# Decay exponents of a chunked state-space mixer, made from differences of split running sums instead of a masked GpSimd product

### Which function is being tuned?

```python
adt = (dt * a)                          # per token and head
a_cs = jnp.cumsum(adt, axis=-1)         # running sum within a chunk
seg = a_cs[..., :, None] - a_cs[..., None, :]
lmat = jnp.exp(jnp.where(causal, seg, -jnp.inf))
cb = jnp.einsum('bclgn,bcsgn->bcgls', cc, bc)
y_diag = jnp.einsum('bcgels,bcsgep->bclgep', cb[:, :, :, None] * lmat, xdt)
...
y_off = jnp.einsum('bclgn,bcgepn,bcgel->bclgep', cc, prev_states, jnp.exp(a_cs))
y = (y_diag + y_off).reshape(bsz, seq, SSD_HEADS, SSD_HEAD_DIM) + xh * d_skip[:, None]
gated = (y * jax.nn.silu(z))
gated = rms_norm(gated, 1.0)
```

### Which lines change?

GpSimd no longer writes R. The running sums that TensorE makes already (`t_le` times `adt`) are kept once more without Exp, split by VectorE into a rounded part and a rest, with both signs, 4 x 32 columns for each chunk (`cums_in_parts`). In the chunk loop TensorE transposes one chunk's sums (128 x 128) into a bank of the same ring of three, ScalarE makes five 128 x 128 pieces of it by Identity with a scale and a bias per partition (`parts_of`: sums or ones in rows of 32), and TensorE makes each quarter of the exponents by one float32r matmul over 32 rows (128 x 512 out) in place of the float32 matmul over 128 rows. The float32r matmul that adds -1e30 stays, as does Exp. The ring's waits are listed ahead (`freed`), since the banks now also take the transposed sums. ScalarE does the pieces of chunks 0 and 1 ahead of the first Exp. `rows_of` makes the columns of scales and biases, once, in VectorE's queue just before the transposes.

```diff
@@ -2182,7 +2182,6 @@
                             .then_inc(sent[g], 16)
                 for g in range(2):
                     pool.wait_ge(sent[g], 32)
-                next_part.gpsimd(pool)
 
             @block.tensor
             def _(pe):
@@ -2984,7 +2983,8 @@
         self.parts = [rounded(nc, S, f"sj_part{i}", at, 2, self.CAP) for i, at in enumerate(places)]
         S.ss_ident = rounded(nc, S, "ss_ident", YY0 + 2048, P)
         S.ss_early = rounded(nc, S, "ss_early", YY0 + 2048 + 128, P)
-        self.R = A.view(XC0, SSD_H, P)
+        S.ss_cum_hi = rounded(nc, S, "ss_cum_hi", SM0 + 768, NT, SSD_H)
+        S.ss_cums, S.ss_pick = A.view(XC0, NT, 4, 32), A.view(M_SMALL + 280, 42)
         self.quarters = [3, 0, 1, 2]
         self.jobs = [(m, h) for m in range(10) for h in range(2)]
         self.s = semaphores(nc, S, ctx, "sj", "r0 r1 hi lo done free taps conv zero silu in_ act exped dve adt sums ea"
@@ -3096,7 +3096,7 @@
                                    start=True, stop=True)
                 mm.then_inc(s.sums, 1)
         pe.wait_ge(s.silu, 12)
-        pe.wait_ge(s.ea, 3)
+        pe.wait_ge(s.ea, 4)
         for n, (m, h) in enumerate(self.jobs):
             if n >= 4:
                 pe.wait_ge((s.fd, s.fa)[n % 2], (n - 4) // 2 + 1)
@@ -3164,21 +3164,40 @@
                 for n, dst in enumerate((V.ea, V.ds, V.et)):
                     nc.scalar.activation(dst, self.pt[:, 0, n * P:(n + 1) * P].rearrange("p (c h) -> p c h", h=SSD_H),
                                          ACT.Exp).then_inc(s.ea, 1)
+                nc.scalar.activation(V.e, self.pt[:, 0, 0:P].rearrange("p (c h) -> p c h", h=SSD_H), ACT.Copy)\
+                    .then_inc(s.ea, 1)
         for n, (m, h) in enumerate(self.jobs):
             if n % 2:
                 act.wait_ge(s.turned, n + 1)
                 nc.scalar.activation(self.place(m, h), self.ps_of(n), ACT.Copy).then_inc(s.fa, 1)
 
-    def gpsimd(self, pool):
-        s, S, V = self.s, self.S, self.V
-        pool.wait_ge(s.adt, 1)
-        pool.wait_ge(s.turned, 4)
-        pool.tensor_tensor(self.R, S.t_le.unsqueeze(1).broadcast_to([P, SSD_H, P]),
-                           V.adt[:, 0, :].unsqueeze(2).broadcast_to([P, SSD_H, P]), ALU.mult)
-
     def zero(self, dve):
         for j in range(4):
             self.nc.vector.memset(self.pads[j][:, 0:4], 0.0).then_inc(self.s.zero, 1)
+
+    def rows_of(self, step):
+
+        nc, S, s = self.nc, self.S, self.s
+        one = S.ss_pick[:, 0:32]
+        step(nc.vector.tensor_reduce(one, S.ident.rearrange("p (q j) -> p j q", q=4), AX, ALU.add))
+        nc.vector.tensor_tensor(S.ss_pick[:, 32:36], one[:, 0:4], one[:, 4:8], ALU.add)
+        nc.vector.tensor_tensor(S.ss_pick[:, 36:40], one[:, 8:12], one[:, 12:16], ALU.add)
+        nc.vector.tensor_reduce(S.ss_pick[:, 40:41], one[:, 8:16], AX, ALU.add)
+        nc.vector.tensor_reduce(S.ss_pick[:, 41:42], one[:, 0:8], AX, ALU.add)
+
+    def cums_in_parts(self, dve, step):
+
+        nc, S, s = self.nc, self.S, self.s
+        cum = self.V.e.rearrange("p c (q h) -> p c q h", h=4)
+        hi = S.ss_cum_hi[:, :, :].bitcast(F32).rearrange("p c (q h) -> p c q h", h=4)
+        to = lambda n: S.ss_cums[:, :, :, 4 * n:4 * n + 4]
+        dve.wait_ge(s.ea, 4)
+        nc.vector.tensor_copy(S.ss_cum_hi[:, :, :], self.V.e)
+        step(nc.vector.memset(S.ss_cums, 0.0))
+        nc.vector.tensor_copy(to(0), hi)
+        nc.vector.tensor_tensor(to(1), cum, hi, ALU.subtract)
+        nc.vector.tensor_scalar(to(2), hi, -1.0, None, ALU.mult)
+        nc.vector.tensor_tensor(to(3), hi, cum, ALU.subtract)
 
     def vector(self, dve):
         nc, S, s, V = self.nc, self.S, self.s, self.V
@@ -3217,7 +3236,10 @@
         dve.wait_ge(s.done, 2 * self.N_SC + 4 * NT)
         nc.vector.tensor_copy(S.ss_ident[:, :], S.ident)
         nc.vector.tensor_scalar(S.ss_early[:, :], S.t_le, -1.0, 1e30, ALU.add, ALU.mult)
+        self.rows_of(step)
         for n, (m, h) in enumerate(self.jobs):
+            if n == 6:
+                self.cums_in_parts(dve, step)
             if n % 2 == 0:
                 dve.wait_ge(s.turned, n + 1)
                 nc.vector.tensor_copy(self.place(m, h), self.ps_of(n)).then_inc(s.fd, 1)
@@ -3962,7 +3984,9 @@
     V = ssd_small(S)
     dt, adt, ea, ds, et, dsk = V.dt, V.adt, V.ea, V.ds, V.et, V.dsk
     at = XC0
-    R = A.view(at, SSD_H, P)
+    cums, pick = S.ss_cums, S.ss_pick
+    lead = [rounded(nc, S, f"ss_lead{i}", SM0 + 640 + i * P, P) for i in range(2)]
+    trail = [rounded(nc, S, f"ss_trail{i}", at + T + i * HALF, 4, P) for i in range(2)]
     E = [A.view(at + 2048 * (1 + i), SSD_H, P) for i in range(2)]
     xds = A.view(at + 6144, SSD_W)
     st = A.view(at + 7168, SSD_W)
@@ -3984,10 +4008,23 @@
     with memory(S) as ctx:
         v = semaphores(nc, S, ctx, "lv", "r0 r1 hi lo")
         S.ssd_sent = semaphores(nc, S, S.past_ssd, "sz", "sent")
-        s = semaphores(nc, S, ctx, "ss", "consts R skip xdt xds G seg E M offs decayed added Y summed y_ok kept st_mm"
+        s = semaphores(nc, S, ctx, "ss", "consts cum parts skip xdt xds G seg E M offs decayed added Y summed y_ok kept st_mm"
                                       " upd sq ms root inv diag turned outa outd")
         pa = S.lru_banks = psum(nc, S.past_ssd, "ss_a", 3, PSB)
         pg = psum(nc, ctx, "ss_g", PSB)
+        freed, cum_bank, seg_bank = [], {}, {}
+
+        def takes(table, n, *until):
+            table[n] = len(freed)
+            freed.append(until)
+
+        for kind, c in [("cum", 0), ("cum", 1), ("seg", 0), ("cum", 2), ("seg", 1), ("seg", 2)] + \
+                [(kind, c) for c in range(3, NC) for kind in ("cum", "seg")]:
+            if kind == "cum":
+                takes(cum_bank, c, s.parts, 5 * c + 5)
+            else:
+                for q in range(4):
+                    takes(seg_bank, 4 * c + q, s.E, 4 * c + q + 1)
         pd = psum(nc, ctx, "ss_d", 2, PSB)
         po = psum(nc, ctx, "ss_o", 2, PSB)
         with block_of(nc, S) as block:
@@ -4012,10 +4049,6 @@
                     pool.wait_ge(s.skip, c + 1)
                     pool.tensor_tensor(hd(xt[:, c, :]), hd(xt[:, c, :]), bh(dt[:, c, :]), ALU.mult).then_inc(s.xdt, 1)
                     if c + 1 < NC:
-                        pool.wait_ge(s.seg, 4 * c + 4)
-                        pool.tensor_tensor(R, S.t_le.unsqueeze(1).broadcast_to([P, SSD_H, P]),
-                                           adt[:, c + 1, :].unsqueeze(2).broadcast_to([P, SSD_H, P]), ALU.mult)\
-                            .then_inc(s.R, 1)
                         pool.wait_ge(s.xdt, c + 1)
                         if c:
                             pool.wait_ge(s.st_mm, c)
@@ -4023,6 +4056,15 @@
 
             @block.tensor
             def _(pe):
+                def free(bank):
+                    if bank >= 3:
+                        pe.wait_ge(*freed[bank - 3])
+
+                def cums_of(c):
+                    free(cum_bank[c])
+                    pe.transpose(pa[:, cum_bank[c] % 3, 0:P], cums[:, c, :, :].rearrange("p q j -> p (q j)"), S.ident)\
+                        .then_inc(s.cum, 1)
+
                 def decays(c):
                     tok = slice(c * P, (c + 1) * P)
                     if c:
@@ -4031,15 +4073,13 @@
                         mm = pe.matmul(pg[:, g * P:(g + 1) * P], xc[:, 8 + g, tok], xc[:, 10 + g, tok],
                                        start=True, stop=True)
                     mm.then_inc(s.G, 1)
-                    if c:
-                        pe.wait_ge(s.R, c)
+                    pe.wait_ge(s.parts, 5 * c + 5)
                     for q in range(4):
-                        u = 4 * c + q
-                        if u >= 3:
-                            pe.wait_ge(s.E, u - 2)
-                        pe.matmul(pa[:, u % 3, :], S.t_gt, R[:, 4 * q:4 * q + 4, :].rearrange("p h l -> p (h l)"),
-                                  start=True, stop=False)
-                        pe.matmul(pa[:, u % 3, :].rearrange("p (h l) -> p h l", l=P), ident_r[:, :],
+                        bank, rows = seg_bank[4 * c + q], slice(32 * q, 32 * q + 32)
+                        free(bank)
+                        pe.matmul(pa[:, bank % 3, :], lead[c % 2][rows, :],
+                                  trail[c % 2][rows, :, :].rearrange("p h l -> p (h l)"), start=True, stop=False)
+                        pe.matmul(pa[:, bank % 3, :].rearrange("p (h l) -> p h l", l=P), ident_r[:, :],
                                   early_r[:, :].unsqueeze(1).broadcast_to([P, 4, P]), start=False, stop=True)\
                             .then_inc(s.seg, 1)
 
@@ -4050,9 +4090,13 @@
                                       diag[:, k // 4, :], start=True, stop=True)
                     t.then_inc(s.turned, 1)
 
+                cums_of(0)
+                cums_of(1)
                 decays(0)
                 for c in range(NC):
                     tok = slice(c * P, (c + 1) * P)
```

(20 more changed lines are left out.)

### What does the profiler show before the change?

One profiled execution on the slowest core, in us unless ns is written; L12 is line 12 of the kernel. 1 busy time (PEld: TensorE's weight loads), 2 busy tenths in 40 slices (PEclk: granted clock), 3 DMA queues, 4 the chain that ended last, 5 costly groups with the idle time before them and its releaser, 6 DMA issues. The chain is left out here.

```text
span 2394.4 us, 26559 instructions
## 1 busy us (share of the span) xinstructions
PE 2253.8 (94%) x10450; PEld 1687.7 (70%) x10450; DVE 1376.9 (58%) x2061; ACT 807.1 (34%) x1365; POOL 296.8 (12%) x237
## 2 busy tenths in 40 slices
PE   6999988886999999999999799999998999997999
PEld 3454864475778888888888578976778876444887
DVE  3769547566798655554465775139664386655210
ACT  3100113253472333333534432234462231345110
POOL 1000000020224333220000100036200000021000
PEclk9999989867999999999999999999999998898999
DMA  7540017304343322226534221000212111003232
GB/s 270 160 139 9 27 39 257 135 1 141 120 137 115 103 80 88 80 101 239 187 105 127 86 56 52 19 1 27 88 50 89 27 44 70 6 15 119 71 84 57
DMA packets 214980, 216.76 MB, mean 91 GB/s; under 512 B 18850, under 2 KB 171738, under 8 KB 213928
## 3 DMA queue, kind: packets, MB, share of 16 engines
q1 hardware_dynamic: 198732, 194.70, 25.9%
q0 software_dynamic: 4240, 14.45, 1.7%
q10 hardware_dynamic: 11884, 5.91, 0.9%
HBM read 172.12 MB, written 41.74 MB: 89 GB/s over the span
## 5 line engine op out<-in xcount | busy, mean ns | idle before, releaser
L2269 PE MATMUL bk_in<-t_part,a 128*128 128x512 f32 x1272 | 294.7, 390 | 1.3 <-DVE arena L2738 0.9
L2269 PEld LDWEIGHTS bk_in<-t_part,a 128*128 128x128 f32 x1272 | 238.4, 188 | 53.2 <-issue 3.0
L2288 PE MATMUL bk_in<-hid_part,b_part 128*128 128x512 f32 x1056 | 242.0, 391 | 3.1 <-DVE b_part L2618 3.1
L2288 PEld LDWEIGHTS bk_in<-hid_part,b_part 128*128 128x128 f32 x1056 | 198.1, 188 | 46.4 <-DVE b_part L2618 3.9
L991 PE MATMUL fr_ps<-arena,work 128*128 128x512 f32 x384 | 168.2, 599 | 5.0 <-DMA work<-in_w_in 5.0
L4316 PE MATMUL fo_ps<-fo_hi,fo_part 128*128 128x512 f32 x512 | 161.9, 395 | 10.6 <-DVE fo_lo L4360 10.6
L3066 PE MATMUL bk_in<-h_part,sj_part 128*128 128x512 f32 x576 | 135.9, 396 | 6.7 <-DVE h_part L2773 5.3
L991 PEld LDWEIGHTS fr_ps<-arena,work 128*128 128x128 f32 x384 | 73.5, 193 | 96.0 <-issue 90.9
L3510 PE MATMUL aj_ps<-h_part,aj_part 128*128 128x512 f32 x576 | 137.8, 400 | 0.0
L2269 PE MATMUL bk_out<-t_part,a 128*128 128x512 f32 x576 | 134.8, 389 | 0.0
L3066 PEld LDWEIGHTS bk_in<-h_part,sj_part 128*128 128x128 f32 x576 | 108.3, 189 | 33.8 <-issue 6.2
(11 more groups left out here) (645 smaller groups left out, 3991.9 us busy)
## 6 DMA issues: line engine op xcount, KB each, us to landing
work<-in_w_mod SPq DMA_DIRECT2D x24, 1024.0 KB, 8.2
w_raw<-in_w_ffn_out SPq DMA_DIRECT2D x43, 512.0 KB, 3.8
work<-in_w_in SPq DMA_DIRECT2D x25, 512.0 KB, 3.9
g_raw<-in_w_ffn_in SPq DMA_DIRECT2D x24, 512.0 KB, 3.9
hid_raw<-kept_hid SPq DMA_DIRECT2D x22, 512.0 KB, 4.8
w_raw<-in_w_in SPq DMA_DIRECT2D x20, 512.0 KB, 3.8
w_raw<-in_w_out SPq DMA_DIRECT2D x16, 512.0 KB, 3.8
work<-in_w_out SPq DMA_DIRECT2D x8, 1024.0 KB, 6.9
```

The source lines that it names most:

```text
L2269: mm = pe.matmul(bank, ring[n % 4][a][:, k, :], moving[:, b, k, :], start=(opens and k == 0 and j == 0), stop=(k == HK - 1 and j == 2), sk ...
L2288: mm = pe.matmul(pi[:, m, :], w_part[n % 2][:, a, at:at + P], hid_part[k][:, b, :], start=(k == 0 and j == 0), stop=(k == FT - 1 and j == 2))
```

### How long did it take before?

| | |
|---|---|
| time, median of 3 runs | 2396.33 us |
| span of the profiled execution | 2394.4 us |
| TensorE (PE) busy | 2253.8 us (94%) |
| VectorE (DVE) busy | 1376.9 us (58%) |
| ScalarE (ACT) busy | 807.1 us (34%) |
| GpSimd (POOL) busy | 296.8 us (12%) |
| chunk loop of the state-space stage | about 1590 to 1706 us of the span |
| in 48 us of that loop (1642 to 1690): DVE, PE, ACT, POOL busy | 47.66, 45.18, 24.72, 28.26 us |
| granted TensorE clock there | 1.00 of full speed |

### Faster or slower?

The kernel needs nearly the same time, 0.2% less.

The changed kernel takes 2390.89 us (median of 12 runs) against 2395.66 us for the kernel before (12 runs): ratio 0.998, 95% interval 0.9973 to 0.9988, that is 3 to 6.5 us faster. The forecast was 2381 us, 15.5 us faster; the measured time lies at the upper edge of its range and under a third of the gain came.

A forecast was written before the change was run, and what follows sets the result against it. VectorE, held up by GpSimd, was taken to set the chunk loop's pace, with TensorE the limit afterwards. Five rounds -12.5 us, first round -8, start +5 summed to -15.5 us: 2381 us, range 2371 to 2391.

The forecast's parts named there:

- VectorE stands behind GpSimd: Chunk loop: VectorE waits on GpSimd, state's multiply 2794 ns against about 1.2 us for its size, small diagonals 1091 ns each.
- TensorE becomes the limit: Chunk rounds: with 2.5 us less, TensorE needs some 12 us and sets the pace; about 12.2 us a round.
- What it needs for the exponents: TensorE's float32 matmul records, 34.4 us, should fall by about 20 us, an estimate, 2.5 us a chunk.
- About +5 us at the start: Stage start: split sums and masks cost VectorE some 3 us, ten ScalarE pieces delay the first chunk about 2.5 us.
- About -8 us in the first round, 2.5 us in each of five more: Chunk rounds: first, where R and diagonals collide longest, gains about 8 us; five more gain 2.5 us each, -12.5 us.
- The other side: ScalarE's pieces and table loads lengthen each round about 0.5 us, start costs 6 us: about 2406 us; slower given 0.04.

### Why was the prediction wrong?

It forecast a faster kernel, 2381 us in place of 2396.33, and it got faster, but by 4.8 us and not 15.5. By the traces, the gain that came is VectorE's, freed of R, the 128 x 2048 product that GpSimd no longer writes. What is missing went to two losses on TensorE, matmuls that wait for each other because their shapes alternate (9 to 10 us) and a clock at half after waits at the start (4 to 6 us). Together they are more than the missing 10.7 us, since the forecast had left TensorE 12.2 us a round (from one chunk's sum to the next), and about 11.3 us is reached without them.

**VectorE stands behind GpSimd: right.** With R gone the state's multiply averages 1435 ns in place of 2794 and a diagonal 288 ns in place of 1091. The Trainium skill, "Trainium Architecture — The Big Picture" (What this means for kernel authors), says that VectorE and GpSimd share a port pair by an exclusive lock; the two falls agree with it. R itself held the state's multiply. The diagonals mostly ended with GpSimd's next multiply, that of the decayed inputs, which is still there; with R gone it no longer meets them (in one round it starts at 1642.47 us, and the diagonals start at 1640.91 and take 0.49).

**TensorE becomes the limit: right. What it needs for the exponents: wrong, and this is the step that failed most.** The prediction took 2.5 us a chunk off TensorE, because the float32 records of 34.4 us should fall by about 20. They fell by 17.0, to 17.4 us, but busy sums aren't pace: one quarter of a chunk's exponents took 1.09 us from start to start before and takes 0.85 us after, so a chunk saves 1 us. The new 32-row matmul alternates with the 128-row matmul that adds the mask, and each starts 0.42 us after the other. With the exponents' matmul over 128 rows, so that the shape stays (the decays are then wrong, the count of instructions is the same), a quarter takes 0.47 us, rounds fall from 12.8 us (without a clock dip) to about 11.3, and the kernel takes 2380.5 us, 10.4 less than the changed one. With the mask's matmul cut to 32 rows instead (the mask then covers only a part), it takes 2381.9 us, 9.0 less. So neither row count is at fault: the main cause of the missing gain is the change of shape between neighbouring matmuls, 9 to 10 us. The Trainium skill, "TensorEngine Tiling (Array Packing)" (Key Properties), says that changing the tiling mode, not just the tile, drains TensorE. The trace agrees: 0.42 us between starts with the change and 0.23 us with 128 rows throughout. The prediction did not reckon with it.

These 9 to 10 us hold more than the pace. Without the change of shape the rounds also had no clock dips, which cost the changed kernel's profiled execution about 1.5 us in each of two rounds. With 128 rows the half clock at the start was shorter too (14 us in place of 20), and with the mask at 32 rows three quarters of a chunk ran side by side. How much the pace is worth by itself was not measured; rounds without a dip put it at 1.5 us each. Both edits leave wrong values, so they show the cost and aren't a repair.

**TensorE's clock wasn't in the sum.** After the transposes TensorE waits for the stage to begin and then 1.39 us for ScalarE's first pieces (the copies of the transposed sums that feed the new matmul); from 1598 to 1618 us its granted clock is 0.50, the lower of its two levels (1.2 GHz). The kernel before had 3 us of it. The first chunk's product takes 7.06 us in place of 3.7. With 14 matmuls whose result nobody reads put into the waits of the first chunk it takes 3.76 us, and the kernel 2386.6 us, 4.3 less; on top of the 128 rows the same matmuls bring 6.0 us (2380.5 to 2374.4). This is the second cause. The Trainium skill, "TensorE: Matmul & The Clock Gate" (The HAM clock gate), says that the default state is throttled and activity releases it; that filling the waits kept the clock full agrees. The busy time of the records alone doesn't tell it here: they show TensorE busy for 19.22 of the 20 us at 0.50.

**"About +5 us at the start": right for the first Exp, short for the first chunk.** The transposes end 1.65 us later by VectorE's split sums, where 3 were reckoned, and from the stage's start to the first Exp it takes 5.25 us in place of 1.81, 3.4 more where 2.5 were reckoned. That the first Exp comes 5.1 us later, counted from the first transpose (16.73 against 11.64 us), comes from two misses of opposite sign. The second has a part that was not thought of: the ten pieces took 3.6 us, and the load of Exp's table, 1.28 us, comes behind them (ScalarE's timeline of the changed kernel), where before it ran while TensorE made the first exponents:

```profile
1597.61 1.28 ACT L4173 ACT_TABLE_LOAD   x1
1598.90 1.57 ACT L4173 ACTIVATE work<-ss_a 128x512 f32<-128x512 f32 x3
```

The first chunk's sum is 7.5 us late, by the half clock in its product; with the waits filled it was 4.2 us late. With chunk 1's pieces moved behind the first Exps, the first Exp came 1.7 us earlier, the clock fell all the same, and the kernel took 2392.9 us: nothing gained.

**"About -8 us in the first round, 2.5 us in each of five more": mis-sized, and one round too many.** The first round fell from 25.91 to 21.24 us, -4.7; with the waits filled it was 17.63 us, -8.3, so the half clock took the rest. The next four fell by 8.2 in all (61.12 to 52.94), near 2 each in spite of two rounds with a clock dip (14.33 and 14.34 us beside 12.8). The fifth, which R hadn't disturbed before, rose from 10.59 to 13.00 us. It shouldn't have been counted among the gains: at the forecast's own 12.2 us a round it had to rise, since TensorE sets it now. Of the 12.6 us between the forecast's -15.5 and the profiled stage's -2.9 us, the start has 2.5, the first round 3.3, the next four 1.8 and this fifth 4.9. That the kernel with 128 rows came within 1 us of the forecast is therefore luck: its first sum was 7.5 us late, its first round fell by 9.7, the next four by 16.1 in all, and the fifth rose by 0.8.

**The other side, ScalarE's pieces in the chain of each chunk so that no round gets shorter: no.** The pieces' records average 462 ns, but they overlap; ten took 3.6 us (1593.99 to 1597.59), 0.36 each, near the forecast's 0.37. In the rounds ScalarE makes them while TensorE is at the chunk's product, and rounds fell to about 11.3 us with the same pieces once TensorE's shape stayed. No table loads came on top: twelve in the stage before and twelve after, six of them ahead of Exps.

Open: why the clock also dips for some 4 us in single rounds where TensorE shows no gap before it. With either edit that takes away the change of shape no dip was seen in the rounds; that the change of shape causes them is argued from that, not shown by itself. Open too is why the half clock at the start lasted 14 us with 128 rows but 20 and 21 us with 32.

### What carries over to other kernels?

When a matmul is made cheaper, read the distance from start to start in the timeline, with its neighbours, not the sum of busy time; here fewer rows saved little because the next matmul had another shape. A new dependency at the start of a stage can cost more than its length where it leaves TensorE waiting: look at the granted clock behind it. When another engine's interference is taken away, work out the next limit from its own undisturbed pace before counting the gain, and count it only in rounds that were disturbed.

### What did the runs show of the hardware?

- At full clock a float32r matmul with a 128x512 result started 0.23 us after its neighbour of the same shape (128 rows), and 0.42 us after one with another row count.
- Matmuls of different 32-row groups ran side by side: six in 0.73 us, where six with 128 rows, 0.23 us apart, need about 1.4.
- The granted clock stayed at 0.50 for 20 us, though TensorE's records show it busy for 19.22 of them.
- A 128x2 operation of VectorE took 0.15 us where it fell between two of GpSimd's multiplies, and up to 1.52 us before the change and 1.42 us after it where it began inside one (1662.98 to 1664.40 us, GpSimd's multiply from 1662.48 to 1664.38).
